# A transformer trunk on 8 cores: another order of the opening and of the late modulation matrices, and four weight pieces multiplied in plain fp32

### What does this kernel compute?

```python
h = rmsnorm(x, w) * (1 + scale1) + shift1        # adaLN
proj = h @ in_proj                                # all projections of the three mixers
a = neighborhood_attention(q, k, v, rpb)          # 8 heads of 64, window 8 x 16 on a 16 x 64 grid
b = bidirectional_gla(...)                        # 4 heads, 64-wide keys, 128-wide values, chunks of 16
d = bidirectional_gla(...)                        # HGRN2: 4 heads, 128-wide keys, gates from f
m = sum(sigmoid(gate_i) * (branch_i @ br_proj_i)) # per channel gated merge
x = x + gate1 * (m @ out_proj)
h2 = rmsnorm(x, w2) * (1 + scale2) + shift2
x = x + gate2 * ((silu(h2 @ up_a) * (h2 @ up_b)) @ down)
return rmsnorm(x, w_final)
```

### What was edited?

1. **Stream and planner.** Matrices 14 and 15 come ahead of w4, 16 ahead of w6, 17 and 18 ahead of w8, 19 to 22 one by one from w9 to w12, 23 ahead of w17. `_from` now follows weight loads only, and rounds the moment at which a slot comes free up rather than down. VectorE does 14 and 15 ahead of the keys of head 0, 16 and 17 in heads 2 and 3, 18 to 22 each a step earlier than before; 12 and 13 now stand behind the low part of `P_F[0]`.
2. **Opening.** The low part of w0 is made in two halves between the scaled chunks (`first_low`, `first_lo`), that of w1 behind the last chunk; 14 products of ones and zeros run on PE ahead of the first products; the first value piece is evacuated in the order 4, 5, 6, 7, 3, 0, 1, 2.
3. **Plain up pieces.** `P_UP[7::4]` (w53, w57, w61, w65) go to `RAW_ONLY`.
4. **Waits.** `tell` increments without waiting, for the level differences, level products and selections, and UL; U is no longer waited for by its own engine; `low_part` no longer waits for the load itself.
5. **Attention.** The high part of `P_G[2]` goes ahead of ScalarE's first exponential of `attend(0)`.

```diff
-P_HGV = [piece("v", [("v", n) for n in range(8)], half=i, br=0) for i in range(2)]
+P_HGV = [piece("v", [("v", n) for n in ([4, 5, 6, 7, 3, 0, 1, 2] if i == 0 else range(8))], half=i, br=0) for i in range(2)]
...
-RAW_ONLY = [P_LR] + P_OUT + P_UP[0:1]
+RAW_ONLY = [P_LR] + P_OUT + P_UP[0:1] + P_UP[7::4]
...
-STREAM += [("w", 2)] + [("ada", e) for e in range(11, 14)] + [("w", n) for n in (3, 4, 5, 6)] + [("ada", 14), ("w", 7), ("w", 8), ("w", 9)]
+STREAM += [("w", 2)] + [("ada", e) for e in range(11, 14)] + [("w", 3), ("ada", 14), ("ada", 15), ("w", 4), ("w", 5), ("ada", 16), ("w", 6)]
...
-    _from = max(_from, int(_at))
+    if _e[0] == "w":
+        _from = max(_from, int(_at) if _at < 2 else math.ceil(_at))
...
+        def tell(ins, semaphore):
+
+            count[semaphore.name] = count.get(semaphore.name, 0) + 1
+            ins.then_inc(semaphore, 1)
...
-            engine.wait_ge(raw_ld[k], 16 * NTH_LOAD[("w", p)])
             engine.wait_ge(hi_done, HIGHS.index(p) + 1)
...
-                elif kind == "up" and p == P_UP[0]:
+                elif kind == "up" and p in RAW_ONLY:
                     for k in range(KD):
-                        pe.wait_ge(h2_ready, k + 1)
+                        if p == P_UP[0]:
+                            pe.wait_ge(h2_ready, k + 1)
...
+            def idle_products(n):
+
+                for _ in range(n):
+                    pe.matmul(PG[:, 0:256], ONES, ZERO[:, 0:256], start=True, stop=True)
+
             def first_products(k, lows):
 
+                if not lows:
+                    pe.wait_ge(first_lo, k // 4 + 1)
...
-            weights(0)
+            idle_products(14)
...
             def attend(k):
+                if k == 0:
+                    high_part(P_G[2])
...
-            low_part(dve, 0)
...
+            def first_low(half):
+
+                c = (half * T, half * T + T)
+                dve.wait_ge(hi_done, 1)
+                ins = tt(part(LO, slot_of(0), *c), part(RAW, slot_of(0), *c), high_cols(0, *c).bitcast(F32), ALU.subtract)
+                ins.then_inc(first_lo, 1)
+
             for k in range(0, KD, 2):
                 scaled_chunk(k)
                 scaled_chunk(k + 1)
+                if k == 0:
+                    first_low(0)
...
-                if k == 4:
+                if k == 0:
+                    first_low(1)
+                if k == 6:
                     low_part(dve, 1)
...
+                if h == 0:
+                    ada_rows(14)
+                    ada_rows(15)
                 dve.wait_ge(f_ready, 3 * h + 1)
...
+                if h >= 2:
+                    ada_rows(14 + h)
...
-                    if l in (1, 3, 5):
-                        ada_rows(20 + l // 2)
...
-                own(dve, tt(U[:, i % 2, :], SG[:, i % 2, :], bank(p, 0)[:, P:2 * P], ALU.mult), u_ready)
-                dve.sem_inc(bank_free[ring_no(p, 0) % NBANK], 1)
+                tt(U[:, i % 2, :], SG[:, i % 2, :], bank(p, 0)[:, P:2 * P], ALU.mult).then_inc(u_ready, 1)
...
                 if p == P_HGV[1]:
-                    for e in range(8, 14):
+                    for e in range(8, 12):
                         ada_rows(e)
                     low_part(dve, P_F[0])
+                    ada_rows(12)
+                    ada_rows(13)
...
                 if p == P_GK1:
                     low_part(dve, P_GV1)
-                    ada_rows(18)
-                    ada_rows(19)
+                    ada_rows(21)
+                    ada_rows(22)
```

More of the change, by code:

```diff
@@ L163, in low_split @@
     return COLS
-NTH_DVE = [sum(SLOT[("w", q)] == SLOT[("w", n)] and low_split(q) > 0 for q in range(n + 1)) for n in range(NP)]
+NTH_DVE = [sum(SLOT[("w", q)] == SLOT[("w", n)] and low_split(q) > 0 for q in range(1, n + 1)) for n in range(NP)]
 NTH_POOL = [sum(SLOT[("w", q)] == SLOT[("w", n)] and low_split(q) < COLS and q not in RAW_ONLY for q in range(n + 1)) for n in range(NP)]
@@ L556, in level_diff @@
                 c = slice(half * LEVELS[l], (half + 1) * LEVELS[l])
-                own(engine, engine.tensor_tensor(level_half(l, d, half), v[:, :, :, c], r[:, :, :, c], ALU.subtract), diff_ready[d])
+                tell(engine.tensor_tensor(level_half(l, d, half), v[:, :, :, c], r[:, :, :, c], ALU.subtract), diff_ready[d])
         @block.gpsimd
@@ L702, in turn @@
             def turn(use, tiles):
-                take_pm(use)
+                if use[0:2] == "ut" and use != "ut0":
+                    pe.wait_ge(ut_lo, PM_AT[use] - PM_AT["ut0"])
+                else:
+                    take_pm(use)
                 for n, src in enumerate(tiles):
@@ L1399, in level_products @@
                         x, c = level_half(l, d, half), slice(half * s, (half + 1) * s)
-                        own(dve, tt(x, x, blocks(m[:, :, :], s)[:, :, :, c], ALU.mult), x_ready if half else dve_step)
+                        tell(tt(x, x, blocks(m[:, :, :], s)[:, :, :, c], ALU.mult), x_ready)
             def level_select(l):
@@ L1479, in turn_low @@
                 dve.wait_ge(hi_sem, hi_n)
-                own(dve, tt(lo, PM[:, 0:n * P].rearrange("p (a b) -> p a b", b=P), hi.bitcast(F32), ALU.subtract), semaphore)
+                ins = tt(lo, PM[:, 0:n * P].rearrange("p (a b) -> p a b", b=P), hi.bitcast(F32), ALU.subtract)
+                if use[0:2] == "ut":
+                    tell(ins, semaphore)
+                    return
+                own(dve, ins, semaphore)
                 dve.sem_inc(pm_free, 1)
```

36 lines of the change are left out of this document (21 added, 15 removed).

### Where does the old version spend its time?

The page is one execution under the profiler, slowest core; times in us unless marked ns, Lnnn a source line. Parts: engine busy times, 40 slices in busy tenths (PEclk is TensorE's granted clock), DMA queues, the critical chain, the costliest instruction groups (busy, mean ns, idle before and its releaser), DMA issues.

```text
span 598.1 us, 9309 instructions; the slowest of 8 cores (592.0 to 598.1 us)
## 1 busy us (share of the span) xinstructions
PE 546.5 (91%) x3668; PEld 477.5 (80%) x3668; DVE 408.7 (68%) x621; ACT 318.5 (53%) x413; POOL 17.7 (3%) x18
## 2 busy tenths in 40 slices
PE   4759797999999999989998899899999989999995
PEld 1147797888885898879998899688997779999884
DVE  3366836377656665669599974655679667888894
ACT  5623343233335462383744336765898257877861
POOL 0000000000000000000222200000000000000000
PEclk9979899899999999999999999999999989999999
DMA  8956695202101332703433238999599999999910
GB/s 248 342 192 254 202 271 179 113 10 72 35 10 63 105 142 96 287 41 135 157 102 111 71 141 252 337 325 339 191 290 293 342 330 326 332 342 335 353 82 35
DMA packets 21939, 117.89 MB, mean 197 GB/s; under 512 B 2168, under 2 KB 6664, under 8 KB 9096
## 3 DMA queue, kind: packets, MB, share of 16 engines
q1 hardware_dynamic: 21896, 117.30, 58.2%
HBM read 116.76 MB, written 0.53 MB: 196 GB/s over the span
## 4 chain that ended last, share of the span: by engine, by line
PE 46%; DVE 23%; DMA 13%; issue 8%; ACT 8%; SPq 1%; DVEq 0%; ACTq 0%
PE BANK L594 26%; DMA RAW<-in_stream 13%; PE PG L695 5%; DVE RAW L1262 5%; DVE LO L537 4%; DVE XB L1400 4%; ACT HI L922 2%; PE PM L706 2%; PE BANK L617 2%; PE PG L719 2%; PE PG L763 2%; DVE A L1405 1%; PE BANK L651 1%; DVE XB L557 1%; DVE PX L1321 1%
## 5 line engine op out<-in xcount | busy, mean ns | idle before, releaser
L537 DVE TENSOR_TENSOR LO<-RAW,HI 128x2048 fp32r<-128x2048 f32 (+1 forms) x73 | 164.5, 2262 | 30.4 <-ACT HI L922 23.1
L594 PE MATMUL BANK<-HI,HS 128*128 128x256 f32 x880 | 164.0, 288 | 7.4 <-DVE LO L537 3.8
L922 ACT ACTIVATE HI<-RAW 128x2048 fp32r<-128x2048 f32 x72 | 135.9, 1892 | 25.6 <-DMA RAW<-in_stream 15.8
L594 PEld LDWEIGHTS BANK<-HI,HS 128*128 128x128 f32 x880 | 138.2, 193 | 10.6 <-DVE LO L537 4.5
L594 PE MATMUL BANK<-LO,HS 128*128 128x256 f32 x440 | 125.0, 284 | 0.0
L594 PE MATMUL BANK<-HS,HI 128*128 128x512 f32 (+1 forms) x384 | 111.7, 369 | 4.0 <-DVE LO L537 4.0
L594 PEld LDWEIGHTS BANK<-LO,HS 128*128 128x128 f32 x440 | 85.0, 193 | 0.0
L594 PEld LDWEIGHTS BANK<-HS,HI 128*128 128x128 f32 x384 | 70.5, 190 | 14.8 <-DVE LO L537 4.2
L594 PE MATMUL BANK<-HS,LO 128*128 128x512 f32 (+1 forms) x192 | 70.3, 366 | 0.0
L1262 DVE CUSTOM_DVE_ANT_0 RAW<-RAW,CB 128x1024 f32<-128x1024 f32 x36 | 44.1, 1225 | 37.6 <-DMA RAW<-in_stream 36.4
L594 PE MATMUL BANK<-HI,H2H 128*128 128x256 f32 x168 | 48.4, 288 | 0.0
(11 more groups left out here) (266 smaller groups left out, 791.1 us busy)
## 6 DMA issues: line engine op xcount, KB each, us to landing
RAW<-in_stream SPq DMA_DIRECT2D x100, 1024.0 KB, 9.9
XT<-in_xt SPq DMA_DIRECT2D x4, 1024.0 KB, 12.9
BIAS<-in_bias SPq DMA_DIRECT2D x8, 320.0 KB, 9.7
RAW<-in_stream SPq DMA_DIRECT2D x2, 512.0 KB, 4.3
G<-gate_rows SPq DMA_DIRECT2D x2, 512.0 KB, 12.4
CSTG<-in_cst SPq DMA_DIRECT2D x1, 640.0 KB, 5.7
CB<-in_c SPq DMA_DIRECT2D x1, 512.0 KB, 5.3
XO<-in_xo SPq DMA_DIRECT2D x1, 512.0 KB, 12.1
```

The source lines that it names most:

```text
L537: ins = engine.tensor_tensor(part(LO, k, *c), part(RAW, k, *c), high_cols(p, *c).bitcast(F32), ALU.subtract)
L594: last = pe.matmul(to, l, r, start=(k == 0 and m == 0), stop=(k == n - 1 and m == 2))
L922: F(high_cols(p, 0, width), part(RAW, k, 0, width), ACT.Copy).then_inc(hi_done, 1)
```

### How fast was the old version?

| what | us |
|---|---|
| runs (median 613.34) | 603.54, 613.34, 615.22 |
| profiled execution | 599.95 |
| its span, slowest core (core 2) | 598.1 |
| spans of the 8 cores | 592.0 to 598.1 |
| PE, VectorE (DVE), ScalarE (ACT), GpSimd busy in it | 546.5, 408.7, 318.5, 17.7 |
| moved by DMA | 117.89 MB, mean 197 GB/s |

### What was predicted before the run?

TensorE (PE), busy 546.5 of 598.1 us, was taken as the bound until about 520 us, then VectorE. Terms -7.9 -5.2 -3.8 -4.2 +2.9 -0.7 sum to -18.9: 581.0 profiled, 594 for the median; range 578 to 605.

### Faster or slower?

The edit saved 2.9% of the run time.

| what | us |
|---|---|
| four runs of the changed kernel (median 585.23) | 584.82, 585.21, 585.25, 585.31 |
| four runs of the kernel before | 601.34, 603.54, 613.34, 615.22 |
| ratio | 0.9713, 95% interval 0.9682 to 0.9744 |
| profiled execution, its span (core 0) | 585.31, 583.5 |

Faster by 2.9%, some 17 us (15 to 19). The forecast of 594 was the forecast of the profiled execution, 581.0, plus the 13.4 us by which the median known then, 613.34, lay above the profiled execution. The working itself was a sum against that execution, so it is held against the two profiled executions: 599.95 to 585.31, -14.6, where the sum said -18.9.

What follows compares the result with a forecast made beforehand.

Steps and rivals of the forecast that it cites:

- Opening: Start to second value piece: earlier start, clock kept by idle products, low part of w1 moved, new evacuation order: -7.9 us.
- First f piece: f pieces ahead of the GLA stage: f0's low part ahead of matrices 12 and 13, -5.6, f1's late, +0.4: -5.2.
- The slack of 8.74: VectorE's idle time ahead of K of head 0, claimed to fit the work of two matrices, 5.9 us.
- Rival (a): Loads of 14 and 15 land 9 to 11 us after issue, delaying K and f1: saving 8 to 14; chance 0.16.
- GLA stage: Waits behind KB (2.4) and the copies (2.0) go, less 0.8 for matrices 21 and 22: -3.8 us.
- Level stage: Four waits of L736, 4.3 us, end as three matrices and VectorE's waits for its own results go: -4.2 us.
- Behind the outputs: After attention outputs: new stall of 4.8 ahead of g0 plus half clock, less the gain at g2's high part: +2.9 us.
- Up and down: Up stage: VectorE's period falls from 3.15 to 2.87, split pieces take 2.9, plain ones cost PE 0.67 more: -0.7 us.
- (b): Larger gain: w20's low part finds its gap covered, ups run at PE's pace: saving 24 to 27, about 588; chance 0.08.
- (d): Slower: landing waits for matrices 14 to 17 stall PE once per head: +6, 619; chance 0.02.
- (e): Opening set by w0's landing and the rounds, idle products at half clock and late: saving 12.6, 600.7; chance 0.04.
- (c): Up stage: transfers at 333 GB/s become the bound, 3.15 us a piece: 596.5; chance 0.1, inside the forecast's range.

Runs made afterwards that it cites:

- lo1back: Changed kernel with the low part of w1 back behind chunks 4 and 5 on VectorE: 590.0 and 590.1 us.
- noidle: Changed kernel without the 14 products of zeros ahead of the first products: median 587.9 us.
- b_f0: Kernel before with only the low part of w2 (f0) moved ahead of modulation matrices 12 and 13: ratio 0.994 to the kernel before.
- f1lo: Changed kernel with the low part of w3 (f1) ahead of matrices 14 and 15 on VectorE: 584.4 us.
- comb2: Changed kernel with the edits of f1lo, g0 and nop, 18 idle products rather than 14, and matrix 15 moved into head 1: 572.65 us.
- b_light: Kernel before with modulation matrices 20 to 22 left out but for 16 of each 1024 columns: ratio 0.990 to the kernel before.
- ownlv: Changed kernel with VectorE waiting again for its own level differences, products and selections, on a lower-clock chip: ratio 0.981 to the kernel before.
- g0: Changed kernel with the split of w20 (g0) back at its former place: 579.0 us.
- nop_own2: nop with VectorE waiting again for its own U and UL, at full clock: 582.5 to 583.1 us.
- nop: Changed kernel with w53, w57, w61 and w65 split again, so no plain up pieces but the first: 583.9 us.
- second set: The runs ownlv, b_f0, b_light and a first try of nop_own2's edit, on a chip with a lower clock late in the program.

### Why was the prediction right or wrong?

The direction and the size class were right: -14.6 by the profiles for a forecast of -18.9, and 585.2 lies inside the range of 578 to 605. The point, 594, is 9 too high, and two errors lie in it that partly cancel: the 13.4 us carried over to the median, and 4.3 us of gain that did not come. That they have opposite signs is luck; the misses of the single stages also offset each other in part.

1. **Opening: right, -7.3 for -7.9.** Start 35.34 for 35.1, sums 37.45 for 37.3, evacuation wait 0.45 for 0.4. lo1back shows the low part of w1 (4.2 for 4.4), noidle the idle products (2.7 for 1.6). The halves of w0's low part and the new order of evacuation have no run of their own; their sizes are read from the trace. The text has the 14 products end at 33.8 and PE start at 35.1, but gave that rest no price: on some cores the clock fell in it, on others not, and the prediction had only the cases of all or none.
2. **First f piece: wrong, +0.5 for -5.2.** The step that failed is "the LO of f1, queued behind K, comes 0.4 after PE wants it". The part undone was right (b_f0: 5.6), the new stall was sized at 0.4 and is 3.2 with 3.1 of clock behind it. Matrix 14 can only be loaded into the slot that matrix 13 leaves at 94.4, and landed 7.7 us later, not 6.3 (matrix 15 goes to the slot of w1, not to one of 12 or 13, and was not waited for); and both matrices, 5.9 us, then K, 1.2, then the low part, 2.3, follow one after another. The slack of 8.74 that I set against the work of two matrices was mostly consumed by waiting for that load, before any work. Its worst bound, 0, was just passed (the mean of the eight cores is 0.0). f1lo confirms the cause of the stall and shows that K stood behind the same matrices (1.76); comb2 clears both. Rival (a) had this mechanism; its stall came, with a load of 7.7 us and not of 9 to 11, but the other terms did not fall with it.
3. **GLA stage: the waits went as forecast, size -5.0 for -3.8 (-3.6 in the mean of the cores).** Both 0.6 waits stayed, the others went. b_f0 suggests that this stage had been paced by the loads; which of the moves in the stream did it stays open.
4. **Level stage: mechanism right, size -5.2 for -4.2, outside its own bound of -4.3.** The matrices are 4.4 of it (b_light), the released waits 0.9 (ownlv). What ended PE's waits was the selection's release of the bank, not the differences, on the same queue. The bound was wrong because I took a wait of PE to cost its length. Each costs 0.16 to 0.24 more: from one level's scores to the next the trace of before took longer than that of after by 1.78 (its gap 1.62), 1.62 (1.40), 1.06 (0.82) and 0.65 (0.42).
5. **Behind the outputs: right, +3.4 for +2.9.** The wait is 4.70 for 4.8; the clock cost 2.5 rather than 1.7. The run g0 gives 6.2 back for 6.5, and 7.2 in the stretch itself.
6. **Up and down: the size was right, the reason was not.** -1.1 for -0.7; plain pieces 3.57, split 2.9. But "without these waits", VectorE's waits for its own results, was the wrong cause: nop_own2 puts them back at no cost, and VectorE's 2.87 was reached with them in place, the same number as the prediction's by chance. The larger part of what went, 0.29 of the 3.15, was the `sem_inc` instructions and the load's wait. And once VectorE's period is 2.87, plain pieces are a pure loss of 0.65 each: this follows from the numbers of the step itself, and the text did not draw it.

Of the rivals, (b), (d) and (e) did not occur, and (c) is refuted by nop. PE's wait for RDIAG, mostly 2.7 us, is 4.1 in comb2; its chain goes back to a load, as in nop, through a late low part with the additions X behind it:

```profile
442.10 12.25 DMA RAW<-in_stream
```

Left open is what caused the lower clock of the second set.
